# Duplicate expert rows are matched from row 28 instead of row 32, with the work around the mates reordered

## The edit

FIRST_MATCHED goes from 32 to 28, so 36 rows are matched and 28 are not. MAINS stays 24, and second dots are carried by rows 28 to 51 instead of 32 to 55. The marks are made in five blocks, the first of four rows ahead of the first dots. Rows 16 to 19 are dotted after the match instead of before it; rows 16 to 23 are dotted and added before the mates are matched, and only rows 24 to 27 behind. The gates are routed in four releases of 6. ScalarE makes the first, rounded copy of the tokens, early, where VectorE made it just before the mates.

```diff
-FIRST_MATCHED = 32
+FIRST_MATCHED = 28
 MATCHED = ROWS - FIRST_MATCHED
 MAINS = 24
 MARK = 80
+ROUTED = MAINS // 4
-BLOCKS = [(0, 8), (8, 16), (16, 24), (24, 32)]
-EARLY = 2
+BLOCKS = [(0, 4), (4, 12), (12, 20), (20, 28), (28, 36)]
+EARLY = 3
...
         def block_of(g):
-            return g // 8
+            return (g + 4) // 8
...
-            def route_gates():
+            def route_gates(a, b):
                 pe.wait_ge(match_copied, mates_copied(MAINS // FOUR))
-                for s in range(MAINS):
+                for s in range(a, b):
                     last = mm(routed_gates(s), mate_rows[:, s, :].bitcast(f32), gate_halves[:, :, :].rearrange("p h n -> p (h n)"), True, True)
-                last.then_inc(match_summed, 1)
+                    if s % ROUTED == ROUTED - 1:
+                        last.then_inc(match_summed, 1)
...
-            pe.wait_ge(final_ready, 1)
+            pe.wait_ge(rows_kept, 1)
...
             read_cells(6, MATCHED // FOUR)
-            add_rows(*GROUPS[4])
-            for n in range(5, BEFORE - 2):
+            for n in range(4, BEFORE - 1):
                 add_rows(*GROUPS[n])
             turn_mates()
-            route_gates()
-            add_rows(*GROUPS[BEFORE - 2])
+            route_gates(0, MAINS)
...
+            sc.wait_ge(x2_done, 1)
+            act(token_parts[:, :], Q[0][:, :], ACT.Copy, scale=ss2[:, 2:3]).then_inc(rows_kept, 1)
...
-            for n in range(3, BEFORE - 2):
+            for n in range(3, BEFORE - 1):
                 gelu_of(n)
                 diag_of(n)
             copy_mates()
-            for n in range(BEFORE - 2, BEFORE):
+            for n in range(BEFORE - 1, BEFORE):
...
             def part_tokens():
 
-                chain(V.tensor_scalar(token_parts[:, :], Q[0][:, :], ss2[:, 2:3], None, ALU.mult))
                 V.scalar_tensor_tensor(token_parts[TOK:, :], Q[0][TOK:, :], ss2[TOK:, 2:3], token_parts[TOK:, :].bitcast(f32), ALU.mult, ALU.subtract)
...
             def match_gates(a, b):
-                dve.wait_ge(match_summed, gates_routed())
                 for s in range(a, b):
+                    if s % ROUTED == 0:
+                        dve.wait_ge(match_summed, gates_routed(s + 1))
...
             make_numbers()
-            dve.wait_ge(x2_done, 1)
+            mark_keys(range(0, 1))
+            dve.wait_ge(rows_kept, 2)
             dot_rows(0)
...
-            mark_keys(range(0, EARLY))
+            mark_keys(range(1, EARLY))
             choose(3)
             mark_keys(range(EARLY, len(BLOCKS)))
             gates_of_pair(3)
             dot_rows(3)
-            dot_rows(4, 0, 1)
+            take_cells(0, 1)
             weigh(3)
-            dot_rows(4, 1)
-            take_cells(0, 1)
-            weigh(4)
             take_cells(1, MATCHED // FOUR)
             match_rows()
-            for n in range(5, BEFORE - 2):
+            for n in range(4, BEFORE - 1):
                 dot_rows(n)
                 weigh(n)
             part_tokens()
             match_mates()
-            dot_rows(BEFORE - 2)
-            weigh(BEFORE - 2)
             dot_rows(BEFORE - 1)
-            match_gates(0, FOUR)
+            match_gates(0, ROUTED)
             weigh(BEFORE - 1)
-            match_gates(FOUR, MAINS)
+            match_gates(ROUTED, MAINS)
```

More of the change, by code:

```diff
@@ L205, in build_program @@
         products = [y_rows[:, :], sb(matching, "products", [128, D])[:, :]]
+        sb(matching, "marks_tail", [128, 512])
         oh1T = sb(matching, "oh1T", [128, MATCHED, 128], bf16)
@@ L309, in build_program @@
         y_stored = sem("y_stored")
-        sq_added, final_spread, final_ready = sem("sq_added"), sem("final_spread"), sem("final_ready")
+        sq_added, final_spread, rows_kept = sem("sq_added"), sem("final_spread"), sem("rows_kept")
         constants_set, pads_set, sq_ready, x_ready, total_ready = (
@@ L374, in mates_turned, with gates_routed @@
             return 2 * fours + 1 + n
-        def gates_routed():
-            return 2 * fours + 1 + MAINS // FOUR + 1
+        def gates_routed(n):
+            return 2 * fours + 1 + MAINS // FOUR + (n + ROUTED - 1) // ROUTED
         def mates_fetched(n):
-            return gates_routed() + n
+            return gates_routed(MAINS) + n
         def marks_copied(n):
@@ L1054, in _ @@
             sc.wait_ge(final_spread, 1)
-            act(final_gain[:, :], bank(3, 0), ACT.Copy).then_inc(final_ready, 1)
+            act(final_gain[:, :], bank(3, 0), ACT.Copy).then_inc(rows_kept, 1)
+            sc.wait_ge(x2_done, 1)
+            act(token_parts[:, :], Q[0][:, :], ACT.Copy, scale=ss2[:, 2:3]).then_inc(rows_kept, 1)
             gate_of(0)
```

## What the kernel has to compute

```python
    v1, i1 = lax.top_k(s1, PEER_TOPK)
    v2, i2 = lax.top_k(s2, PEER_TOPK)
    cand = (v1[..., :, None] + v2[..., None, :]).reshape(B, L, PEER_HEADS, PEER_TOPK * PEER_TOPK)
    best, flat = lax.top_k(cand, PEER_TOPK)
    expert = (jnp.take_along_axis(i1, flat // PEER_TOPK, axis=-1) * N_KEYS
              + jnp.take_along_axis(i2, flat % PEER_TOPK, axis=-1))
    gate = jax.nn.softmax(best, axis=-1).astype(x.dtype)
    ...
        ue = u[eb]
        ve = v[eb]
        act = jax.nn.gelu(jnp.einsum('bthkd,btd->bthk', ue, xb))
        return jnp.einsum('bthk,bthkd->btd', gb * act, ve)
```

## Baseline

| | us |
|---|---|
| median of 3 runs | 282.32 (282.15 to 282.32) |
| the profiled execution | 281.14 |
| its span, slowest core | 279.3 (cores 276.5 to 279.3) |
| busy: VectorE / TensorE / ScalarE / GpSimd | 217.9 / 215.2 / 86.6 / 73.1 |
| HBM read | 91.41 MB |

### Profiler output for the unedited kernel

One profiled execution on the slowest core, in us unless ns is written; L12 is line 12 of the kernel. 1 busy time (PEld: TensorE's weight loads), 2 busy tenths in 40 slices (PEclk: granted clock), 3 DMA queues, 4 the chain that ended last, 5 costly groups with the idle time before them and its releaser, 6 DMA issues.

```text
span 279.3 us, 3952 instructions; the slowest of 8 cores (276.5 to 279.3 us)
## 1 busy us (share of the span) xinstructions
PE 215.2 (77%) x1254; PEld 111.0 (40%) x1254; DVE 217.9 (78%) x710; ACT 86.6 (31%) x239; POOL 73.1 (26%) x82
## 2 busy tenths in 40 slices
PE   7899999999994673774387918999477966965793
PEld 3676445556863540222255303963112312211220
DVE  3556674454599989799989999977999999999471
ACT  3337335521222352139683013210012012012124
POOL 1110000000167405273002526116314424425000
PEclk9999999999999599596558968659859779779779
DMA  5999999999989999999999999999999999999940
GB/s 137 302 327 305 349 322 332 337 347 345 332 291 299 344 340 334 347 341 348 336 343 347 338 340 309 334 339 321 348 347 334 351 340 337 352 340 325 302 173 38
DMA packets 16535, 88.52 MB, mean 317 GB/s; under 512 B 2621, under 2 KB 3901, under 8 KB 7413
## 3 DMA queue, kind: packets, MB, share of 16 engines
q0 software_dynamic: 9520, 63.71, 67.0%
q1 hardware_dynamic: 6996, 24.57, 26.7%
HBM read 91.41 MB, written 0.26 MB: 328 GB/s over the span
## 4 chain that ended last, share of the span: by engine, by line
PE 31%; DVE 25%; DMA 21%; issue 11%; ACT 7%; POOL 2%; SPq 2%; DVEq 0%; POOLq 0%; ACTq 0%
PE Q L464 28%; DMA ring<-experts,expert 10%; DMA ring<-experts,fetched 8%; DVE products L1432 4%; DVE ring L1426 3%; DMA x<-x_cols 3%; DVE y_rows L1510 3%; POOL ring L1114 2%; ACT marks L887 2%; DVE y_rows L1426 2%; DVE oh L1488 1%; DVE topi L1342 1%; ACT w_diag L887 1%; ACT L887 1%; SPq L411 1%
## 5 line engine op out<-in xcount | busy, mean ns | idle before, releaser
L464 PE MATMUL Q<-ring,w_diag 128*64 128x512 f32 x256 | 76.7, 733 | 30.5 <-ACT w_diag L887 24.1
L1114 POOL DMA_INDIRECT ring<-experts,expert x32 | 33.7, 1053 | 108.6 <-DVE expert L1367 57.5
L464 PEld LDWEIGHTS Q<-ring,w_diag 128*64 128x64 f32 x256 | 19.3, 162 | 72.6 <-issue 36.9
L1114 POOL DMA_INDIRECT ring<-experts,fetched x30 | 31.3, 1042 | 54.1 <-PE Q L464 47.3
L1426 DVE CUSTOM_DVE_ANT_0 ring<-ring,Q 128x1024 f32<-128x1024 f32 x32 | 37.3, 1217 | 2.0 <-DMA ring<-experts,expert 2.0
L1426 DVE CUSTOM_DVE_ANT_0 y_rows<-ring,Q 128x1024 f32<-128x1024 f32 x28 | 34.1, 1217 | 1.8 <-DMA ring<-experts,fetched 1.6
L887 ACT ACTIVATE acts<-dots,ss 128x4 f32<-128x4 f32 (+2 forms) x18 | 5.3, 297 | 87.4 <-DVE dots L1426 87.4
L1432 DVE CUSTOM_DVE_ANT_0 products<-ring,Q 128x1024 f32<-128x1024 f32 x24 | 29.2, 1217 | 2.2 <-PE Q L464 2.1
L464 PE MATMUL Q<-token_parts,mate_rows 128*128 128x512 f32 x48 | 20.4, 520 | 3.6 <-DVE mate_dots L1432 3.6
L887 ACT ACTIVATE w_diag<-small_t,weight 128x64 f32<-128x64 f32 x62 | 16.6, 337 | 17.7 <-DVE weight L1443 12.7
L464 PEld LDWEIGHTS Q<-token_parts,mate_rows 128*128 128x128 f32 x48 | 8.8, 225 | 24.8 <-issue 14.8
(11 more groups left out here) (266 smaller groups left out, 310.7 us busy)
## 6 DMA issues: line engine op xcount, KB each, us to landing
wq<-w_query SPq DMA_DIRECT2D x8, 1024.0 KB, 21.1
w_conv<-w_conv SPq DMA_DIRECT2D x12, 512.0 KB, 14.2
x<-x_cols SPq DMA_DIRECT2D x8, 264.0 KB, 7.3
w_out_conv<-w_out SPq DMA_DIRECT2D x2, 1024.0 KB, 21.8
w_out_att<-w_out SPq DMA_DIRECT2D x2, 1024.0 KB, 24.6
w_first_t<-w_first SPq DMA_DIRECT2D x8, 208.0 KB, 7.5
w_uq_t<-w_uq SPq DMA_DIRECT2D x1, 768.0 KB, 10.8
ring<-experts,expert POOLq DMA_INDIRECT x32, 23.3
```

Of the source, the lines that this page charges most:

```text
L464: return nc.tensor.matmul(out, lhsT, rhs, start=start, stop=stop)
L1114: nc.gpsimd.indirect_dma_start(ring[:, n % SLOTS, :], None, experts_d, bass.IndirectOffsetOnAxis(ap=index, axis=0), bounds_check=NK * NK - ...
```

## Forecast, written ahead of the run

VectorE and the row transfers were both taken to bound the kernel. Fewer rows save 2.0 us, of which 0.9 arrives as VectorE takes over from DMA: 282.3 - 0.9 = 281.4 us, range 279.6 to 283.3 us.

## Timing with the edit

Change in run time: +1.1%.

The changed kernel takes 285.94 us (median of 4 executions, 284.10 to 303.33) against 282.24 us. The ratio is 1.0106, with a 95% interval of 1.0076 to 1.0136: it is slower by about 3 us. Medians here take in executions in which the cores of one die ran slower; the ratios leave them out. The profiled execution took 284.10 us; its cores span 275.5 to 282.3 us, where those of the kernel before spanned 276.5 to 279.3.

The account below looks back on a forecast made before the run.

Parts of the forecast that it names:

- both bounds of the kernel: Whole kernel: VectorE and the row transfers (DMA) both set the time.
- VectorE's slack, 3 us in the kernel before: End of the kernel before: VectorE alone could have ended some 3 us sooner than the row transfers allowed.
- 269.46 us: End of the dots in the kernel before, as the prediction took it; 268.5 us was forecast after the change.
- the gain of 0.9 us: Whole kernel: 0.9 of the 2.0 us saved on row transfers arrives, giving 281.4 us.
- The start of the second dots, 187.7 us instead of 190.1: After index, mates and gate routing, VectorE starts the second dots near 187.7 us instead of 190.1.
- the foretold 157.5: Match index ahead of row 28: ready near 157.5 us instead of 160.6.
- 80.8 us from the second dots to the end of the last dot: VectorE's last stretch: with four more plain dots it needs 80.8 us, ending at 268.5 us.
- The bytes: Row transfers: near 500 rows skipped instead of about 415, 0.7 MB less, 2.0 us at 340 GB/s.
- The way to the slower side: Row 42, issued near 205 us: index or routing 2 us later runs the queue dry, 283.3 us; slower 0.25.
- the foretold place: Row queue at row 42, which waits until row 28 is added and is issued near 205 us.
- VectorE takes over from DMA as the bound: End of the kernel: VectorE becomes the bound, so only 0.9 of the 2.0 us arrives.

Follow-up runs that it names:

- the second profile of the changed kernel: The changed kernel run again as it is, against no other edit, in a second round: 284.74 us (284.15 to 291.85).

## Review

### Why the prediction was wrong

The main cause of the slowdown is that matching from row 28 leaves four plain rows fewer ahead of the index, and this pushes both bounds of the kernel back on the cores that reach the index late. On the slowest core it shows in the row transfers: they stood idle for about 4.4 us more (DMA share 0.95 instead of 0.99 from 145 to 255 us on core 5), and the last rows landed later. VectorE dotted row 61 at 271.40 us after a wait of 1.48 us for it; in the kernel before the same core dotted it at 267.96 us. That is 3.4 us, as much as this core's span grew (278.9 to 282.3 us). VectorE could not have won the time back: four plain dots moved behind the second dots, and if the 3.1 us of waits for rows at its end are taken off, its last dot still starts at 271.2 us, where the latest of the kernel before started at 271.10 us.

With matching put back to row 32 and all else of the change kept, the kernel took 282.51 us, as before (ratio 1.0006, 0.9982 to 1.0029), so the loss belongs to the four rows. How it divides between the two bounds is read from the traces and not shown by a run of its own. With four dots added to the kernel before, and a full queue, it went from 282.06 to 287.92 us (ratio 1.0177, 1.0112 to 1.0242), so VectorE's dots alone can cost as much. With the last four second dots of the changed kernel cut to 128 of 1024 columns it took 286.24 us (ratio 1.0106, the same as without the cut), so VectorE alone is not what ends the changed kernel. No run has matching from row 28 and a queue that stays full to the end.

Point by point:

- **VectorE's slack, 3 us in the kernel before: wrong.** That was read on one core. On core 6 VectorE did wait 4.9 us for rows, but on cores 1 and 3 only 1.2 and 0.6 us, and these ended within 0.6 us of core 6. The dot at 268.24 us, taken for the last, is that of row 61; two more follow, and the last starts at 271.10 us. So 269.46 us, from which the gain of 0.9 us was counted, is not where the dots end (272.3 us).
- **The start of the second dots, 187.7 us instead of 190.1: the step that failed.** The changed kernel's cores 0 to 3 had them at 185.2 to 187.5 us, so the schedule does what was summed. But each profiled execution has one die whose VectorE and TensorE are held up for about 5 to 9 us at 82 to 100 us. The trace of the core that was read shows none of it, though cores 0 to 3 of the same trace do. On core 5 of the changed kernel, held by 8.5 us, the index came at 165.2 us instead of the foretold 157.5, and the second dots at 192.46 us. Comparing held cores with held cores (other cores in the two traces, so with other rows), the second dots moved from 193.6 to 191.2 us on average, a gain of 2.4 us against 4 us more work behind them; on the others they moved from 191.2 to 186.3 us, a gain of 4.9 us. The last dot came 1.9 us later on held cores (269.8 to 271.8 us on average) and 1.4 us sooner on the others. The slowest core sets the time, and that is a held one.
- **80.8 us from the second dots to the end of the last dot: right.** Without waits for rows, 79.9 to 81.4 us were measured.
- **The bytes: too high.** Expected was 0.7 MB less per core; the row queue moved 0.31 to 0.66 MB less, and on core 5 0.32 MB (63.68 to 63.36 MB), worth 0.9 us at 340 GB/s and not 2.0.
- **The way to the slower side: the right danger, at another place and too cheap.** The prediction gave 0.25 to a slower kernel and feared that the row queue runs dry ahead of row 42, near 205 us, if the index is 2 us late, for 283.3 us at most. On core 5 the index was 7.7 us late, and the queue ran dry at 165 to 170 us (DMA share 0.43), where row 28 waits for it. With rows 28 to 31 issued without the index and rows 16 to 19 dotted sooner, this dip was gone, but the queue ran dry at the foretold place: row 42 was issued at 210.44 us, the share at 210 to 215 us was 0.46, and the kernel took 287.69 us. With only the dots of rows 16 to 19 put ahead of the index, the share of core 5 from 145 to 255 us fell to 0.88, VectorE waited 8.35 us for routed gates, and the kernel took 290.39 us.
- **VectorE takes over from DMA as the bound: not on the slowest core.** There rows still landed last, with 3.1 us of waits at the end, 2.7 us in the second profile of the changed kernel. The two bounds stay close: with the last four second dots cut to 128 columns, VectorE's chain lost about 3 us and waits for rows of 1.9 to 5.0 us came in on all cores.

The Trainium skill, in "Perfetto Trace Analysis", section "Optimization Strategy", says that the most-contended engine can change between regimes of a kernel, and that gaps on it should be looked for within the regime. The traces agree, and add that it also differs between the cores of one execution: waits for rows of 0.6 to 4.9 us stand side by side.

What stays open is what causes the hold at 82 to 100 us and what picks its die. The Trainium skill, in "Runtime: NRT & Kernel Launch", section "Instruction fetch mechanics", says that each engine's sequencer streams its instructions with a DMA queue of its own, mostly hidden. The hold falls on matmuls that wait for nothing shown, while the DMA share is 0.99. On the held cores of both profiles no transfer of an instruction queue starts between 84 and 96 us, which speaks against instructions that come late, but no run here shows what the engines wait for.

### What to carry to other kernels

Before work is moved to an engine's last stretch, read the slack of that stretch on every core and not only on the slowest one: the slowest core may be the one with slack, and another, nearly as late, has none. A row that is matched, skipped or fused earlier can save bytes and still lose, if what it displaces leaves the transfers idle or lands on the engine that is the other bound.

Filling a dip of a queue proves little until the whole stretch behind it is read: here the dip at 165 to 170 us was filled, and the same idle time came back at 195 to 215 us, as the share over 110 us (0.95 both times) shows. And adding the disputed work to the kernel before shows that it is enough to cost time, not that it is what costs time in the changed kernel. For that, look at what the last instructions of the changed kernel wait for.

### What the runs showed of the hardware

TensorE's granted clock decides how long the routing of the gates holds VectorE once only one group of dots covers it. On core 2 of the changed kernel the clock at 180 to 190 us was 1.0 (2.4 GHz), and VectorE needed 5.3 us from the first gate to the dot of row 28, which carries the first second dot; on core 0 of the changed kernel's second profile it was 0.50 (1.2 GHz), with TensorE busy for all 10 us, and VectorE needed 9.1 us. The kernel before, with two groups of dots there, needed 5.1 us on every core. So executions of one kernel differ by up to 4 us in this step.

A hold of about 5 to 9 us at 82 to 100 us hits all four cores of one die in every profiled execution. It was on cores 0 to 3 in the profile before, and on cores 4 to 7 in all others, with and without the change. It is no part of the change. In every run with the reordering the core that ended last in the profile was on the held die; in the kernel before, and in it with four dots added, it was not (cores 6 and 1).
